# Expert rows accumulated into x in DRAM, and a per-layer-embedding tail that goes by token tiles

### Which function is being tuned?

```python
x = x + jnp.matmul(merged, w_out)                       # attention part, ends here
x = x + hier_moe(rms_norm(x, g_ffn), w_grp, b_grp, w_rt, b_rt, w_gate, w_up, w_down)
gate = jax.nn.sigmoid(jnp.matmul(rms_norm(x, g_ple), w_ple_gate))     # 1024 x 1024
x = x + gate * jnp.matmul(p_i, w_ple_proj)              # p_i: 512 x 256
return rms_norm(x, g_final)
# in hier_moe, for each block of rows of one expert:
hid = jax.nn.silu(jnp.matmul(xb, w_gate[e_b])) * jnp.matmul(xb, w_up[e_b])
y = jnp.matmul(hid, w_down[e_b])                        # times the token's weight, added to its row
```

### What was edited?

1. The weighted rows of each expert are added by the scatter DMA (`compute_op=ALU.add`) to a DRAM copy of x (`x1_d`), which ScalarE's queue writes right behind the h2 rows. Scatters wait for one another. The array by (token, choice), its reading back and the adds on VectorE go.
2. The small projection is done by TensorE after expert 19, in plain f32, with p and its weight (1.5 MB together) loaded among the experts.
3. The four halves of the last gate's weight are loaded ahead of expert 30's. They take eight slots for good (high and low parts), scaled by the norm's gain as they are split; ScalarE and VectorE split them at experts 29 and 30.
4. The back reads x from DRAM by token tiles, transposes the raw rows, multiplies, applies the inverse root mean square as the sigmoid's scale, and adds, normalizes and stores each tile by itself.

```diff
 # ScalarE's DMA queue, before routing
         act.dma_start(h2_d.rearrange("(t p) d -> p t d", p=P), stage_tok).then_inc(h2_out, 16)
-        act.dma_start(gain[:], g_ple[0:1, :].partition_broadcast(P)).then_inc(gain_in, 16)
+        act.dma_start(x1_d.rearrange("(t p) d -> p t d", p=P), xres).then_inc(x1_out, 16)
+        act.dma_start(g_tail[:], g_ple[0].rearrange("(k p) -> p k", p=P), allow_slow_non_contiguous=True).then_inc(g_tail_in, 16)
         act.wait_ge(fill_ready, 1)
         act.dma_start(table_d.rearrange("(p n) w -> p (n w)", p=P), table[:, 0:NE * CH, :].rearrange("p n w -> p (n w)")
                       ).then_inc(table_filled, 16)
 # order of the loads, in place_loads()
+PROJ_E, GATE_E = 19, 30
+        if h == ("gate", GATE_E, 0):
+            order += [("ple_gate", n, i) for n, i in PLE_GATE]
+        if h == ("gate", PROJ_E + 2, 0):
+            order.append(("ple_proj", 0, 0))
+        order.append(h)
...
+        place[h] = (k, need, count[k])
+        if h[0] == "ple_gate":
+            high[h] = queue.popleft()
+        else:
+            used += 1
+            queue.append((k, used))
 # SyncE: reading back and storing
         for t in range(NT):
-            if t >= 2:
-                sp.wait_ge(pairs_added, t - 1)
-            sp.dma_start(y_in[t % 2], pairs_d[t * 2 * P:(t + 1) * 2 * P].rearrange("(p k) d -> p (k d)", k=2)
-                         ).then_inc(pairs_in[t % 2], 16)
+            sp.dma_start(xres[:, t], x1_d[t * P:(t + 1) * P]).then_inc(tail_in[t], 16)
 # GpSimd: scatter
+            if e == 0:
+                pool.wait_ge(x1_out, 16)
+            else:
+                pool.wait_ge(scattered[(e - 1) % 2], 16 * ((e - 1) // 2 + 1))
             scatter(pair_table[:, e, 1:2], y_sb[:, e % 2], scattered[e % 2])
...
-            pool.indirect_dma_start(out=pairs_d.rearrange("r (h d) -> (r h) d", h=2),
+            pool.indirect_dma_start(out=x1_d.rearrange("r (h d) -> (r h) d", h=2),
                                     out_offset=bass.IndirectOffsetOnAxis(ap=index, axis=0), in_=y, in_offset=None,
-                                    bounds_check=4 * S - 1, oob_is_err=False).then_inc(done, 16)
+                                    bounds_check=2 * S - 1, oob_is_err=False, compute_op=ALU.add).then_inc(done, 16)
 # ScalarE, in the loop over experts
             weigh(e)
+            if e == PROJ_E:
+                project()
+            if e in (GATE_E - 1, GATE_E):
+                for m in range(2):
+                    gate_split_high(2 * (e - GATE_E + 1) + m)
 # VectorE, in the loop over experts
             dve.tensor_copy(ht, h_turns(FIRST)).then_inc(ht_done, 1)
+            if e == GATE_E:
+                gate_split_low(2)
+                gate_split_low(3)
             if e + 1 < NE:
                 hidden(e + 1)
+            if e == GATE_E - 1:
+                gate_split_low(0)
+                gate_split_low(1)
 # VectorE: low parts of the last gate
+        def gate_split_low(m):
+            k = PLACE[("ple_gate",) + PLE_GATE[m]][0]
+            dve.wait_ge(gate_high, m + 1)
+            for q in range(4):
+                i = 4 * PLE_GATE[m][1] + q
+                ins = dve.scalar_tensor_tensor(out=gate_lo[m][:, q * 512:(q + 1) * 512], in0=slot[k][:, q * 512:(q + 1) * 512],
+                                               scalar=g_tail[:, i:i + 1],
+                                               in1=gate_hi[m][:, q * 512:(q + 1) * 512].bitcast(F32),
+                                               op0=ALU.mult, op1=ALU.subtract)
+            ins.then_inc(gate_low, 1)
 # TensorE: the small projection, and the tail (three() is high x high, high x low, low x high)
+            for n in range(2 * NT):
+                m, t = n // NT, n % NT
+                if n >= 2:
+                    pe.wait_ge(proj_done, n - 1)
+                for k in range(PLE // P):
+                    mm = pe.matmul(bank[(1, 7)[n % 2]], pt[:, k, t * P:(t + 1) * P], w[:, k, 512 * m:512 * m + 512],
+                                   start=k == 0, stop=k == PLE // P - 1)
+                mm.then_inc(proj_filled, 1)
...
+        turn_tail(0)
+        turn_tail(1)
+        for t in range(NT):
+            gate_tail(t, 0)
+            if t + 2 < NT:
+                turn_tail(t + 2)
+            gate_tail(t, 1)
 # ScalarE and VectorE in the tail
+        for t in range(NT):
+            sigmoid(t, 0)
+            sigmoid(t, 1)
+            if t + 2 < NT:
+                tail_copy(t + 2)
+            last_square(t)
+            last_root(t)
...
+        for t in range(NT):
+            add_gated(t, 0)
+            add_gated(t, 1)
+            if t + 2 < NT:
+                tail_lows(t + 2)
+            last_norm(t)
```

More of the change, by code:

```diff
@@ L125, in front_steps @@
             st += [("branch_" + x, n, 0)]
[L126 removed]
+    st += turn("merged", KD)[NT:] + [("out", 0, 0), ("out", 0, 1)]
     st += [("out", 1, 0), ("out", 1, 1), ("norm", "ffn", 0)] + turn("h2", KD) + [("router", 0, 0)]
     return st
[L130 to L138, removed]
+FRONT = front_steps()
+WEIGHTS = ("z", "gate_a", "gate_b", "branch_a", "branch_b", "out")
 HALVES = [s for s in FRONT if s[0] in WEIGHTS]
 N_FRONT = len(HALVES)
[L141 removed]
 HALF_OF = {s: n for n, s in enumerate(HALVES)}
[L143 to L145 removed]
+LAST_OF = {"z": 1, "gate_a": 1, "gate_b": 1, "branch_a": 0, "branch_b": 0, "out": 1}
 def last_half(s):
@@ L154, in place_banks @@
     turns = rels = outs = 0
-    for s in FRONT + BACK:
+    for s in FRONT:
         kind = s[0]
@@ L166, in place_banks @@
             continue
-        if kind == "turn" and s[1] in ("h", "h3"):
+        if kind == "turn" and s[1] == "h":
             b = s[2]
@@ L191 @@
 BANK = place_banks()
-GATES = [(s[0], s[1], t) for s in FRONT + BACK if s[0] in ("gate_a", "gate_b", "ple_gate") and s[2] for t in range(NT)]
-BRANCHES = [(s[0], s[1], t) for s in FRONT + BACK if s[0] in ("branch_a", "branch_b", "ple_proj") for t in range(NT)]
+GATES = [(s[0], s[1], t) for s in FRONT if s[0] in ("gate_a", "gate_b") and s[2] for t in range(NT)]
+BRANCHES = [(s[0], s[1], t) for s in FRONT if s[0] in ("branch_a", "branch_b") for t in range(NT)]
 ROPES = ["iq", "ix", "qa", "ka", "qb", "kb"]
 STAGE = {name: n % 2 for n, name in enumerate(ROPES)}
-SPLIT_TURNS = ("h", "oa", "ob", "merged", "h2", "h3", "p")
-ROW_TURNS = ("h", "merged", "h2", "h3")
+SPLIT_TURNS = ("h", "oa", "ob", "merged", "h2")
+ROW_TURNS = ("h", "merged", "h2")
 def tile_and_half(a, i):
@@ L223, with place_loads @@
 assert len(SLOT_REGION) == SLOTS
[L224 to L232, removed]
+PLE_GATE = [(n, i) for n in range(2) for i in range(2)]
+def place_loads():
+    order = []
+    for h in EXPERT_HALVES:
+        if h == ("gate", GATE_E, 0):
[3 more added lines that the diff above has]
+        order.append(h)
+    queue = collections.deque((k, 0) for k in range(SLOTS))
+    place, high, used, count = {}, {}, 0, [0] * SLOTS
+    for h in order:
+        k, need = queue.popleft()
+        count[k] += 1
+        place[h] = (k, need, count[k])
[4 more added lines that the diff above has]
+            queue.append((k, used))
+    return order, place, high, used, [k for k, _ in queue]
+LOADS, PLACE, HIGH, N_USED, OVER_SLOTS = place_loads()
+USED_AT = {h: n + 1 for n, h in enumerate(h for h in LOADS if h[0] != "ple_gate")}
+assert len(OVER_SLOTS) == 6
 def layer_kernel(nc, x, p, g_attn, w_in, w_br_a, w_br_b, w_out, g_ffn, w_grp, b_grp, w_rt, b_rt,
@@ L270, in layer_kernel @@
     slot_at = lambda k: start[SLOT_REGION[k][0]] + 8 * K * SLOT_REGION[k][1]
[L271 to L277, removed]
+    gate_hi, gate_lo = ([nc.alloc_sbuf_tensor_at(f"ple_gate_{name}_{n}{i}", [P, HALF_W], F32R, offset=slot_at(k))
+                         for (n, i), k in zip(PLE_GATE, at)]
+                        for name, at in (("hi", [HIGH["ple_gate", n, i][0] for n, i in PLE_GATE]),
+                                         ("lo", [PLACE["ple_gate", n, i][0] for n, i in PLE_GATE])))
+    raw_at = [raw[:, n % RAW, :] for n in range(N_FRONT)]
+    w_hi_at = [w_hi[:, n % SPLIT, :] for n in range(N_FRONT)]
+    w_lo_at = [w_lo[:, n % SPLIT, :] for n in range(N_FRONT)]
     gain = sb("gain", "gain", [P, D])
@@ L293, in layer_kernel @@
     small = sb("small", "small", [P, 6, S])
+    tail_junk = [sb(f"tail_junk_{t}", ("hi", "lo")[t // 2], [P, D], skip=8 * K + 4 * K * (t % 2))[:] for t in range(NT)]
     ot_hi = {x_: sb(f"ot_{x_}_hi", "qk", [P, NT, S], F32R, skip=8 * K * n)[:] for n, x_ in enumerate("ab")}
@@ L377, in layer_kernel @@
     raw_loaded = [sem(f"front_loaded_{b}") for b in range(RAW)]
-    tail_loaded = [sem(f"tail_loaded_{m}") for m in range(N_TAIL)]
+    gate_high, gate_low, proj_done = sem("gate_high"), sem("gate_low"), sem("proj_done")
+    p_turned, pt_copied, proj_filled = sem("p_turned"), sem("pt_copied"), sem("proj_filled")
+    x1_out, tail_in = sem("x1_out"), [sem(f"tail_in_{t}") for t in range(NT)]
```

(205 more changed lines are left out.)

122 lines of the change are left out of this document (43 added, 79 removed).

### What does the profiler show before the change?

One profiled execution on the slowest core, in us unless ns is written; L12 is line 12 of the kernel. 1 busy time (PEld: TensorE's weight loads), 2 busy tenths in 40 slices (PEclk: granted clock), 3 DMA queues, 4 the chain that ended last, 5 costly groups with the idle time before them and its releaser, 6 DMA issues.

```text
span 1179.2 us, 11941 instructions
## 1 busy us (share of the span) xinstructions
PE 981.9 (83%) x4586; PEld 608.4 (52%) x4586; DVE 362.5 (31%) x827; ACT 293.4 (25%) x513; POOL 104.3 (9%) x114
## 2 busy tenths in 40 slices
PE   3999999999989999985399987777778777787394
PEld 2765887777678888763133332333323332334283
DVE  6225597644642433345000100000000000002834
ACT  5234333444442222231011111111101110112522
POOL 0201203000000000000311111110111011100000
PEclk9989999999999999996699999999999999999597
DMA  7321232011033221618299999999999999999201
GB/s 274 129 86 36 72 110 74 1 36 37 1 126 107 88 91 36 232 63 321 70 411 401 397 404 408 410 402 401 409 405 408 400 400 399 410 412 343 91 1 72
DMA packets 63577, 264.44 MB, mean 224 GB/s; under 512 B 14862, under 2 KB 15502, under 8 KB 38432
## 3 DMA queue, kind: packets, MB, share of 16 engines
q1 hardware_dynamic: 49344, 248.19, 53.9%
q0 software_dynamic: 5376, 8.42, 2.2%
q10 hardware_dynamic: 8800, 7.05, 1.9%
HBM read 259.15 MB, written 12.86 MB: 231 GB/s over the span
## 4 chain that ended last, share of the span: by engine, by line
PE 55%; DMA 33%; DVE 6%; ACT 2%; issue 2%; POOL 1%; SPq 1%; ACTq 0%; POOLq 0%; DVEq 0%
PE psum L604 33%; DMA slot<-in_w_up 30%; PE psum L798 5%; PE psum L698 4%; PE psum L592 4%; PE psum L598 3%; PE psum L799 3%; PE psum L814 2%; DVE rows_tok L1126 1%; DMA h_rows<-rows_tok 1%; DVE act_lo L1162 1%; PE psum L687 1%; DMA y_in_odd<-pair_rows 1%; PE psum L774 1%; SPq L558 1%
## 5 line engine op out<-in xcount | busy, mean ns | idle before, releaser
L798 PE MATMUL psum<-slot,xt 128*64 128x512 f32 x512 | 241.9, 620 | 74.1 <-DMA slot<-in_w_up 72.6
L799 PE MATMUL psum<-slot,xt 128*64 128x512 f32 x512 | 243.3, 623 | 0.0
L798 PEld LDWEIGHTS psum<-slot,xt 128*64 128x64 f32 x512 | 68.6, 142 | 207.8 <-issue 207.0
L604 PE MATMUL psum<-w_hi,act_hi 128*128 128x512 f32 x416 | 165.3, 397 | 6.2 <-DVE act_lo L1162 3.8
L604 PE MATMUL psum<-w_lo,act_hi 128*128 128x512 f32 x416 | 164.0, 394 | 0.0
L604 PE MATMUL psum<-w_hi,act_lo 128*128 128x512 f32 x416 | 164.0, 394 | 0.0
L1371 DVE COPY ht<-psum 128x256 f32<-128x256 f32 x32 | 13.6, 425 | 451.2 <-PE psum L779 451.2
L814 PE MATMUL psum<-slot,ht 128*64 128x512 f32 x256 | 116.7, 598 | 16.5 <-DVE ht L1371 16.5
L815 PE MATMUL psum<-slot,ht 128*64 128x512 f32 x256 | 116.7, 598 | 0.0
L476 DVE TENSOR_TENSOR w_lo<-raw,w_hi 128x2048 fp32r<-128x2048 f32 (+1 forms) x31 | 70.0, 2259 | 132.6 <-ACT w_hi L471 132.6
L604 PEld LDWEIGHTS psum<-w_hi,act_hi 128*128 128x128 f32 x416 | 79.6, 191 | 26.1 <-issue 9.8
(11 more groups left out here) (200 smaller groups left out, 1226.9 us busy)
## 6 DMA issues: line engine op xcount, KB each, us to landing
slot<-in_w_gate SPq DMA_DIRECT2D x64, 1024.0 KB, 29.2
slot<-in_w_up SPq DMA_DIRECT2D x64, 1024.0 KB, 29.2
slot<-in_w_down SPq DMA_DIRECT2D x64, 1024.0 KB, 29.6
raw<-in_w_in SPq DMA_DIRECT2D x22, 1024.0 KB, 4.9
raw<-in_w_out SPq DMA_DIRECT2D x4, 1024.0 KB, 5.0
tail_raw<-in_w_ple_gate SPq DMA_DIRECT2D x4, 1024.0 KB, 15.2
rows_tok<-in_x SPq DMA_DIRECT2D x4, 512.0 KB, 6.1
raw<-in_w_br_a SPq DMA_DIRECT2D x2, 1024.0 KB, 5.2
```

What stands on the lines that cost most here:

```text
L604: mms = [pe.matmul(ps, a, b, start=first and n == 0, stop=last and n == 2) for n, (a, b) in enumerate(ops)]
L798: mm_g = pe.matmul(ps[FIRST:2 * FIRST, :], left, g[:, k, :], start=first, stop=last)
L799: mm_u = pe.matmul(ps[0:FIRST, :], left, u[:, k, :], start=first, stop=last)
```

### How fast was the old version?

| what | value |
|---|---|
| median of 3 runs | 1180.7 us |
| profiled execution, its own time | 1181.01 us |
| its span in the profile | 1179.2 us |
| TensorE busy / VectorE / ScalarE / GpSimd | 981.9 / 362.5 / 293.4 / 104.3 us |
| DMA moved | 264.44 MB, mean 224 GB/s |
| 700 to 750 us (among the experts) | TensorE busy 38.67 us of 50, DMA share 1.02, 405 GB/s |
| 1075 to 1100 us | TensorE busy 12.74 of 25 us, DMA share 0.75 |
| 1100 to 1110 us | granted clock 0.50, DMA share 0.00 |
| ScalarE cast to a high part, 128x2048 | 1868 ns mean |
| VectorE low part, 128x2048 | 2259 ns mean |
| ScalarE weighing of y, 128x512 | 687 ns mean |

### What was expected?

The prediction took the experts to be bound by DMA at about 405 GB/s. Its terms, -27 + 14 + 8 + 6 + 8 = +9, gave about 1190 us, range 1177 to 1202, with 0.70 for slower by over 0.3%.

### Did it help?

The kernel now needs 0.55% more time.

The changed kernel took 1188.9 us, median of 10 runs, against 1181.5 us before (10 runs); the ratio is 1.0055, 95% interval 1.0043 to 1.0067, so about 6.5 us slower. Three of the ten runs, at 1224 to 1227 us, were executions with a lower clock; they are in this median but not in the ratio, and the other seven have a median of 1187.8 us. The profiled execution took 1186.75 us with a span of 1184.8 us, against 1181.01 and 1179.2 us.

The account below looks back on a forecast made before the run.

Parts of the forecast that it names:

- The tail: After the last weighed row: about 102 us become about 75, with the gate starting about 16 us after it; 27 us saved.
- The loads moved into the experts: In the experts' DMA stream: weights of gate and projection and p, 5.8 MB at 405 GB/s, cost +14 us.
- The adding scatters: In the experts: scatters also read what they add to, some 4 MB more DMA work, +8 us (0 to 15).
- The split in the last expert: VectorE splits two gate halves before expert 31's hidden rows; hidden transposes and last weighed row slip by about 8 us.
- The routing: Before the experts: clearing of the table waits behind 2 MB more of writes; experts start later by about 6 us.
- The projection among the experts: On TensorE after expert 19: claimed to fit into its slack; its loads are counted in the 5.8 MB.
- the four costs: Against the tail's saving: loads in the experts +14, adding scatters +8, later routing +6, split before expert 31 +8 us.

### Why was the prediction right?

It forecast 1190 us (1177 to 1202) and slower; 1188.9 us and a ratio of 1.0055 (1.0043 to 1.0067) were measured. The main cause of the outcome: the experts are bound by DMA, and the change puts more work into that stretch and into its two ends, 39.0 us from the start to the last weighed row, than its better tail gives back, 33.4 us. Undoing one part at a time took 16.5 us off the kernel (the gate's weight loaded and split behind the experts), 10.3 us (scatters without the add), 9.7 us (the split in the last expert later; the first of these runs holds this too) and 5.3 us (one small transfer later).

- **The tail, forecast -27, was -33.4.** It takes 68.5 us for 101.9. The way was as forecast, the size too small: the gate product started 12.2 us after the last weighed row, where 16 were counted, since the last scatter took 4.38 us and the first tile of x 3.27; the product with the transposes between took 46.4 us (1128.5 to 1174.9, the start of the last sigmoid), where 49 were counted; 9.9 us stood behind it, where 10 were counted.
- **The loads moved into the experts, forecast +14 as bytes over rate, cost about that, and not by bytes alone.** With the gate's 4.19 MB loaded behind the experts instead, the stretch from the first expert product to the last "up" weight fell from 507.8 to 497.6 us: 10.2 us, for the 10.3 us that these bytes take at 405 GB/s. But the forecast took the stream to stay full, and it did not: the gate's weight keeps eight of the 14 slots, SyncE stood 17.4 us for a free one, and from 1040 to 1080 us the queues moved 333 GB/s, against 402 with the gate behind and 400 before the change. The moved bytes and the lost slots were undone together, so that the bytes alone come to 10.3 us may be a coincidence. The weight and rows of the small projection, 1.57 MB, are 3.9 us at 405 GB/s; that part was worked out and not run.
- **The adding scatters, forecast +8, cost about 10.** The same scatters without the add took 10.3 us off the whole kernel and 9.8 us off that stretch; GpSimd's queue fell from 6.9 to 4.9% of the engines' time. The Trainium skill, "DMA: Bandwidth & Descriptors", section "Rules for kernel authors", says that an accumulating DMA reads its destination and writes it later; by that rule, more work for the engines, the traces agree. Together with the moved loads that is 10.2 + 3.9 + 9.8 = 23.9 of the 24.1 us by which the stretch grew; the 3.9 is an estimate, and the other two were undone singly and not together.
- **The split in the last expert, forecast +8, cost about 10.** VectorE made two low parts before expert 31's hidden rows. With those two moved behind, and nothing else, the kernel took 1177.6 us, 9.7 us less, and was then faster than before (0.9973, 0.9956 to 0.9989). TensorE's idle 9.24 us also brought its granted clock down to a mean of 0.66 over 1100 to 1110 us, at the lower of its two levels (1.2 and 2.4 GHz) for part of it; 1.6 of the 10 us are that.
- **The routing, forecast +6, was +7.3, and mostly for another reason: here the number was right by luck.** The step that failed: "the clearing of the table waits behind 2 MB more of writes". In the changed kernel that wait did not end last. What held the routing was ScalarE itself: it stood 13.79 us at the issue of the clearing, behind the transfer of the gain by columns, 1024 elements of 4 bytes, and its exponentials came after that. With only this transfer moved behind the exponentials the routing took 39.1 us for 43.6 and the kernel 1182.7 us. Then the wait that was forecast appeared: GpSimd, which before the change went on to write the table 0.88 us after its last work, stood 3.85 us until the clearing had landed. That is about the other 2.8 us.
- **Left out: the front, -3.3.** The transposes and splitting of p stood in the chain before the output product (2.5 us, from 500.16 to 502.68 us in the chain before) and went among the experts. The rest of the 3.3 us is within what single executions differ: the write of h2 began between 538.8 and 544.0 us in the five profiled executions with the new front.
- **The projection among the experts costs nothing but its bytes, as forecast.** Its 14 us of TensorE stand in the chain after, but the traffic went on: 399 GB/s over 900 to 1000 us against 401 before, and the sum above leaves 0.2 us for it. No run took it out.

The sum of the terms came out at +9 for +5.6 in the spans and about +6.5 in the ratio: the four costs were too small by 6 us in all (36 for 42.3), the gain by 6, and 3 us of the front were left out. That the total came within 2 us is partly luck: these misses cancel.

What stays open: the terms of the tail come from the two traces alone; no run undid a part of it. No run moved the gate's bytes without its slots, or took the projection out.

### What carries over to other kernels?

Where one stage is bound by DMA, moving a weight's load into it costs about its bytes over the rate, here 10.2 us for 4.19 MB, whatever the tail then saves. Look also at the buffers that it keeps: with eight of 14 gone the stream fell from about 400 to 333 GB/s for 40 us. Putting the load behind the stage got 16.5 us back here; count what it does to the small transfers at the stage's end. An engine that does spare-time work inside a pipelined loop must do it behind the step that the next product waits for: one order of statements on VectorE was worth 9.7 us, more than the whole change lost. A transfer of many 4-byte pieces should not be issued by an engine that must issue another transfer and then do work on the critical path.

### What did the runs show of the hardware that was not expected?

- **A transfer of 4-byte pieces stops the engine that issues the next one.** The gain by columns was issued in 0.70 us, but the next issue on ScalarE's queue took 13.79 us; without that transfer in front it took 0.68 us. ScalarE's queue had 8800 packets before and 9696 after, 896 more. That adds up with one packet for each row and each lone element: the gain as rows (128) and p (512) went, x (512) and the 1024 elements came. The Trainium skill, "DMA: Bandwidth & Descriptors", section "Rules for kernel authors", says that a transfer whose last dimension is not contiguous becomes one descriptor for each element; the packets agree. That the issue of the next transfer then stands is what these runs add; which limit it meets they do not show, nor whether it would stand without the 4 MB of rows that were issued ahead of it on the same queue.
- **An adding scatter costs the DMA engines about 10 us for 4.2 MB.** That is close to what reading 4.2 MB more takes at 405 GB/s (10.4 us), although the count of bytes of its queue does not rise (7.32 MB with the add and 7.49 MB without over the same 470 us).
- **Chained scatters feel other traffic.** Beside the gate's weights an adding one took 7.74 us to land for 4.38 with the queues nearly empty, and the next one could not start before. Without the add it is much the same: 3.87 us alone, 6.8 us in the stream of the experts.
